# Attention: the next head's loads in quarters over the steps, row sums two steps later in three buffers, constant rows written in place

## The chip, the core and the metric

The kernel runs on one core of a Trainium2 chip. A core has TensorE (matrix products into PSUM), VectorE, ScalarE and GpSimd for element-wise work, and a sync queue (SP) which here issues the DMA transfers of the attention stage. Each of these works through a list of its own in order; they meet at semaphores. The metric is the device time of one execution in microseconds. Before the change it is 2916.81 us, the median of 3 runs (2915.58 to 2920.79).

## The reference

One decoder layer on 2048 tokens of width 1024: a mixer with three branches (attention, pooling, spatial gating), then a mixture of experts. The change touches only the attention branch: 8 heads of 64, causal, with a forgetting term c that is a running sum along the sequence.

```python
s = jnp.einsum('bhqd,bhkd->bhqk', qb, kb).astype(jnp.float32) * scale
s = s + c[:, :, q0:q1, None] - c[:, :, None, :q1]
s = jnp.where(mask, s, -jnp.inf)
p = jax.nn.softmax(s, axis=-1)
outs.append(jnp.einsum('bhqk,bhkd->bhqd', p.astype(vb.dtype), vb))
```

## The kernel before

The program is a row of stages, each a block with a list per engine: projection, attention (`attend`), merging of the branches, output projection, routing, experts. Queries, keys, values and running sums of the attention stage lie in DRAM, written by the projection.

`attend` works head after head. A head has 4 chunks of 512 queries. For each chunk c the keys up to the diagonal are taken in steps of 256 keys, so chunk c has 2(c+1) steps, a head 20 (`PER_HEAD`), the stage 160. Step t of the stage is step t - 20h of head h. In a step TensorE makes transposed scores (`score`), ScalarE takes the exponential and rounds it to a high part (`exponent`), GpSimd subtracts to get the low part, and TensorE multiplies both parts by the values (`weigh`). The values carry a column of ones, so row 64 of the product is the sum of the weights.

The exponential needs the largest score of each query beforehand. The kernel holds its negative form, the least. A *sweep* computes it ahead: 40 pieces per head of 128 queries by up to 512 keys, two pieces per step, `LEAD` = 11 steps ahead of the scores. TensorE makes a piece into one of two PSUM banks, VectorE reduces it to a column (`reduce_piece`), and when a chunk is swept (`sweep_end`) VectorE reduces the columns (`set_least`). The sync queue then stores that least row to DRAM as 512 single numbers, waits until it has landed, and loads it as row 96 of the query tile `q_a` (lines 1059 to 1068). The chunk's first score waits for this load (`least_loaded`).

When a chunk is finished, ScalarE copies the product out (`copy_out`, three steps after the chunk's last step). The sync queue stores the row of sums to DRAM (step +3), waits for it, and loads it back spread over 64 partitions (step +4). VectorE takes the reciprocal in four quarters (steps +5 and +6, `invert`) and multiplies (`scale_out`, step +6), and the sync queue stores the result (step +8). `o_sb`, `sums` and `y_sb` have two buffers each.

The tiles of a head have two buffers. The next head's are loaded whole: three transfers in step 0 (`load_sweep`), four of 512 KB in step 4 (`load_low`), four of 256 KB in step 6 (`load_v`). At the start of the stage head 0's tiles and head 1's sweep tiles are loaded ahead of the loop over the steps. Before that, rows 64 to 96 of the query and key tiles get constants: GpSimd fills small tiles (lines 994 to 1004), VectorE copies them into both buffers (lines 1179 to 1190), and the sync queue waits for `edges_set`.

The order of the work is written out by hand: each list runs over the steps, and in a step each entry stands where the code has it. TensorE's order in loop step t is the scores of step t+1, two sweep pieces, the weighing of step t-1. VectorE's is two reductions, then what falls into the step for each chunk in ascending order.

Of the kernel before, what the change touches and what calls it, by code (L numbers as in the profile page):

```python
# [14 lines left out]
P = 128  # L15
# [885 lines left out]
def attend(nc, ident, scratch, spent=()):  # L901
# [4 lines left out]
    LEAD = 11  # L906
# [34 lines left out]
    with ExitStack() as ctx:  # L941
# [14 lines left out]
        o_sb = [sb(f"o_sb{b}", [HD + 1, CH]) for b in range(2)]  # L956
        sums = [sb(f"sums{b}", [HD, CH]) for b in range(2)]
# [3 lines left out]
        ones_f = sb("ones_f", [P, NT, 1])  # L961
        edge_q, edge_k = sb("edge_q", [P, CH]), sb("edge_k", [P, CH])
# [7 lines left out]
        consts, edges_set = sem("consts"), sem("edges_set")  # L970
        sweep_loaded = [sem(f"sweep_loaded{b}") for b in range(2)]
        low_loaded = [sem(f"low_loaded{b}") for b in range(2)]
        v_loaded = [sem(f"v_loaded{b}") for b in range(2)]
# [3 lines left out]
        o_copied, sum_stored, sum_loaded = sem("o_copied"), sem("sum_stored"), [sem(f"sum_loaded{b}") for b in range(2)]  # L977
# [6 lines left out]
        def _(pool):  # L984
# [9 lines left out]
            make(pool.memset(edge_q[HD:KA, :], 0.0))  # L994
            make(pool.memset(edge_k[HD:KA, :], 0.0))
            make(pool.memset(edge_q[HD:HD + 2, :], 1.0))
            make(pool.memset(edge_k[ROW_M:KA, :], -1.0))
            make(pool.memset(mask_f[:, :], 0.0))
            make(pool.memset(wide_f[:, :], 0.0))
            make(pool.memset(ones_f[:, :, :], 1.0))  # L1000
# [13 lines left out]
        def _(sp):  # L1014
            def load_sweep(h):

                if h >= 2:
                    sp.wait_ge(scored, (h - 1) * PER_HEAD)
                    sp.wait_ge(swept, (h - 1) * 2 * PER_HEAD)
                else:  # L1020
                    sp.wait_ge(edges_set, 8)
                b, rows = h % 2, slice(h * HD, (h + 1) * HD)
                sp.dma_start(q_a[b][0:HD, :].bitcast(F32), scratch["q_rows"][0][rows, :]).then_inc(sweep_loaded[b], 16)
                sp.dma_start(k_a[b][0:HD, :].bitcast(F32), scratch["k_rows"][0][rows, :]).then_inc(sweep_loaded[b], 16)
                sp.dma_start(k_a[b][HD:HD + 2, :].bitcast(F32), scratch["cum"][h]).then_inc(sweep_loaded[b], 16)

            def load_low(h):
                b, rows = h % 2, slice(h * HD, (h + 1) * HD)
                if h >= 2:
                    sp.wait_ge(scored, (h - 1) * PER_HEAD)  # L1030
                sp.dma_start(q_b[b][0:HD, :].bitcast(F32), scratch["q_rows"][0][rows, :]).then_inc(low_loaded[b], 16)
                sp.dma_start(q_b[b][HD:P, :].bitcast(F32), scratch["q_rows"][1][rows, :]).then_inc(low_loaded[b], 16)
                sp.dma_start(k_b[b][0:HD, :].bitcast(F32), scratch["k_rows"][1][rows, :]).then_inc(low_loaded[b], 16)
                sp.dma_start(k_b[b][HD:P, :].bitcast(F32), scratch["k_rows"][0][rows, :]).then_inc(low_loaded[b], 16)

            def load_v(h):
                b = h % 2
                if h >= 2:
                    sp.wait_ge(weighed, (h - 1) * PER_HEAD)
                src = scratch["v"][:, :, :, h, :, :].rearrange("c p n l d -> p c n (l d)")  # L1040
                for c in range(NCH):
                    sp.dma_start(v_one[b][:, c * TPC:(c + 1) * TPC, 0:2 * HD].bitcast(F32), src[:, c]).then_inc(v_loaded[b], 16)

            load_sweep(0)
            load_low(0)
            load_v(0)
            load_sweep(1)
            for t in range(-LEAD, STEPS + 10):
                h, k = divmod(t, PER_HEAD)
                if k == 0 and 0 <= h < HEADS - 1:  # L1050
                    if h > 0:
                        load_sweep(h + 1)
                if k == 4 and 0 <= h < HEADS - 1:
                    load_low(h + 1)
                if k == 6 and 0 <= h < HEADS - 1:
                    load_v(h + 1)
                for n in range(CHUNKS):
# [11 lines left out]
                    if t == last_step(n) + 3:  # L1069
                        sp.wait_ge(o_copied, n + 1)  # L1070
                        sp.dma_start(scratch["row_sums"][n // NCH:n // NCH + 1, cols], o_sb[n % 2][HD:HD + 1, :]).then_inc(sum_stored, 16)
                    if t == last_step(n) + 4:
                        sp.wait_ge(sum_stored, 16 * (n + 1))
                        if n >= 2:
                            sp.wait_ge(y_done, n - 1)
                        sp.dma_start(sums[n % 2][:, :], scratch["row_sums"][n // NCH, cols].partition_broadcast(HD)).then_inc(sum_loaded[n % 2], 16)
# [7 lines left out]
        def _(pe):  # L1084
            def sweep(n):
                h, i, j = piece_of(n)
                b = h % 2
                if n % (2 * PER_HEAD) == 0:
                    pe.wait_ge(sweep_loaded[b], 48 * (h // 2 + 1))
# [10 lines left out]
            def score(t):  # L1100
                h, c, kt = step_of(t)
                b = h % 2
                if t == first_step(h, 0):
                    pe.wait_ge(low_loaded[b], 64 * (h // 2 + 1))
                if t == first_step(h, c):
# [1311 lines left out]
```

## Time and profile before

| | us |
|---|---|
| median of 3 runs | 2916.81 |
| the profiled execution | 2927.89 |
| its span | 2926.2 |
| TensorE busy (share of the span) | 2607.1 (89%) |
| VectorE busy | 1452.0 (50%) |
| ScalarE busy | 1034.6 (35%) |
| GpSimd busy | 978.5 (33%) |
| attention, first and last exponential | 1247.64 and 1815.64 |

A busy time is the sum over the instructions of an engine; matrix products overlap, so a high share of TensorE does not say that it runs at its peak. The profile gives times in microseconds from the start of the span. "SPq" is the sync queue, "PEld" the loading of weights into TensorE. A line such as L1197 is that line of the kernel before.

### The profile page before, as it was taken

To read this page: it belongs to the slowest core of one execution; us is meant where nothing else is said; L and a number is where in the kernel's file an instruction comes from. 1 tells how busy PE (TensorE), PEld (TensorE's weight loads), DVE (VectorE), ACT (ScalarE), POOL (GpSimd) and SP (SyncE) were. 2 spreads that over 40 slices of the span, in tenths; PEclk is the share of its full clock that TensorE was granted. 3 is DMA by queue.
4 is the path that set the end of the run, shared out by engine and by line. 5 is a ranking of instruction groups with operands and counts; after the bars stand their busy time and mean duration, and the time that the engine had idled before them with its cause. 6 is when DMAs were issued, how large, how long until landed. Compare 5 with 4: busy or idle time off the path is not lost. (4 is left out here: it accounts for less than half of the span.)

```text
span 2926.2 us, 36955 instructions
## 1 busy us (share of the span) xinstructions
PE 2607.1 (89%) x11850; PEld 2081.8 (71%) x11850; DVE 1452.0 (50%) x1803; ACT 1034.6 (35%) x1370; POOL 978.5 (33%) x567
## 2 busy tenths in 40 slices
PE   7999998999999999588888887799989948999996
PEld 5877776888888888455555565588768837777774
DVE  5367754431000000246555554676443368888884
ACT  5222312121111111055555555200021117788884
POOL 2211111111121121056565566343242223344443
PEclk9999999999999999689898988899989969999998
DMA  6233321112222221423333330777554329888884
GB/s 184 75 104 101 104 76 47 45 42 72 68 77 70 68 79 61 94 53 73 73 73 73 73 73 19 242 213 216 136 197 169 138 108 372 293 279 261 289 269 100
DMA packets 245519, 377.38 MB, mean 129 GB/s; under 512 B 38064, under 2 KB 154800, under 8 KB 234160
## 3 DMA queue, kind: packets, MB, share of 16 engines
q1 hardware_dynamic: 231904, 334.40, 36.4%
q0 software_dynamic: 13536, 41.96, 5.6%
q8 instruction: 45, 0.74, 0.1%
q14 instruction: 34, 0.28, 0.1%
HBM read 315.21 MB, written 112.46 MB: 146 GB/s over the span
## 5 line engine op out<-in xcount | busy, mean ns | idle before, releaser
L358 PE MATMUL p_main<-hT_hi,p_w_hi 128*128 128x512 f32 x1504 | 607.2, 404 | 0.0
L358 PE MATMUL p_main<-hT_hi,p_w_lo 128*128 128x512 f32 x1504 | 586.7, 390 | 0.0
L358 PE MATMUL p_main<-hT_lo,p_w_hi 128*128 128x512 f32 x1504 | 586.2, 390 | 0.0
L1010 POOL TENSOR_TENSOR at_p_lo<-at_probs,at_p_hi 128x1024 fp32r<-128x1024 f32 (+1 forms) x160 | 348.6, 2192 | 266.4 <-ACT at_p_hi L1161 265.4
L98 POOL TENSOR_TENSOR p_w_hi<-p_w_raw,ones_col 128x1024 fp32r<-128x1024 f32 x49 | 94.2, 1923 | 919.4 <-PE p_main L358 857.3
L358 PEld LDWEIGHTS p_main<-hT_lo,p_w_hi 128*128 128x128 f32 x1504 | 282.8, 188 | 67.2 <-issue 10.5
L358 PEld LDWEIGHTS p_main<-hT_hi,p_w_hi 128*128 128x128 f32 x1504 | 282.8, 188 | 67.0 <-issue 10.7
L358 PEld LDWEIGHTS p_main<-hT_hi,p_w_lo 128*128 128x128 f32 x1504 | 282.6, 188 | 59.7
L1197 DVE TENSOR_REDUCE at_least<-at_a 128x1 f32<-128x512 f32 (+2 forms) x320 | 180.9, 600 | 175.3 <-PE at_a L1094 116.1
L1157 ACT ACTIVATE at_probs<-at_st 128x1024 f32<-128x1024 f32 (+1 forms) x160 | 150.4, 940 | 292.5 <-PE at_st L1118 144.9
L2296 DVE TENSOR_TENSOR ex_in_lo<-ex_raw_in,ex_in_hi 128x1024 fp32r<-128x1024 f32 x184 | 216.8, 1221 | 40.8 <-ACT ex_in_hi L2225 40.5
L888 DVE COPY p_gate_bias_now<-p_gate_bias 128x1 f32 (+1 forms) x24 | 3.6, 153 | 470.4 <-ACT p_arena L669 470.4
L669 ACT ACTIVATE p_arena<-p_main,p_gate_bias_now 128x512 f32<-128x512 f32 x96 | 66.2, 689 | 450.0 <-PE p_main L358 450.0
L2225 ACT CAST ex_in_hi<-ex_raw_in 128x1024 fp32r x184 | 184.5, 1057 | 69.6 <-issue 45.5
L1114 PE MATMUL at_st<-at_q_a,at_k_a 97*128 97x512 f32 (+1 forms) x320 | 137.3, 429 | 68.6 <-DMA at_q_a<-least 68.6
L1384 PE MATMUL me_ps<-me_y_hi,me_w_hi 128*128 128x512 f32 x384 | 151.1, 394 | 29.9 <-DVE me_y_lo L1438 28.6
L1094 PE MATMUL at_a<-at_k_a,at_q_a 66*128 66x512 f32 (+2 forms) x320 | 114.6, 428 | 69.5 <-DVE at_least L1197 47.1
L2168 PE MATMUL ex_ps_h<-ex_in_hi,ex_xT_hi 128*128 128x512 f32 x368 | 153.6, 417 | 10.6 <-DVE ex_xT_lo L2309 10.6
L1211 DVE RECIPROCAL at_sums<-at_sums 64x128 f32<-64x128 f32 x128 | 111.5, 910 | 103.2 <-DMA at_sums<-row_sums 103.2
L1161 ACT CAST at_p_hi<-at_probs 128x1024 fp32r<-128x1024 f32 (+1 forms) x160 | 154.2, 964 | 5.1
L1384 PE MATMUL me_ps<-me_y_hi,me_w_lo 128*128 128x512 f32 x384 | 150.4, 392 | 0.0
L1384 PE MATMUL me_ps<-me_y_lo,me_w_hi 128*128 128x512 f32 x384 | 150.4, 392 | 0.0
(288 smaller groups left out, 5056.9 us busy)
## 6 DMA issues: line engine op xcount, KB each, us to landing
ex_raw_in<-in_w_dram SPq DMA_DIRECT2D x92, 1024.0 KB
ex_raw_out<-in_w_dram SPq DMA_DIRECT2D x46, 1024.0 KB
p_w_raw<-in_w_in_dram SPq DMA_DIRECT2D x49, 512.0 KB, 4.4
branch_gates<-p_arena SPq DMA_DIRECT2D x96, 256.0 KB, 2.1
me_gate<-branch_gates SPq DMA_DIRECT2D x32, 768.0 KB, 7.1
me_w_raw<-in_w_branch_dram SPq DMA_DIRECT2D x16, 768.0 KB, 9.4
me_y_lo<-branch_out SPq DMA_DIRECT2D x12, 1024.0 KB, 10.3
p_arena<-in_x_dram SPq DMA_DIRECT2D x16, 512.0 KB, 4.0
```

The source lines that it names most:

```text
L358: m = nc.tensor.matmul(main[c][:, :], w[b][:, k, :], h[:, k, cols], start=(n == 0), stop=(n == 3 * KD - 1))
L1010: pool.tensor_tensor(p_lo[t % 3][:, :, left:CH], probs[t % 2][:, :, left:CH], p_hi[t % 3][:, :, left:CH], ALU.subtract).then_inc(low, 1)
L1094: m = nc.tensor.matmul(a_ps[n % 2][:, 0:width], q_a[b][0:HD + 2, i * P:(i + 1) * P], k_a[b][0:HD + 2, j * CH:j * CH + width], start=True, ...
L1114: nc.tensor.matmul(st_ps[t % 2][:, u, left:CH], k_a[b][0:KA, keys], q_a[b][0:KA, queries], start=True, stop=False)
L1157: nc.scalar.activation(probs[t % 2][:, :, left:CH], st_ps[t % 2][:, :, left:CH], ACT.Exp, scale=-1.0).then_inc(exped, 1)
L1161: nc.scalar.copy(p_hi[t % 3][:, :, left:CH], probs[t % 2][:, :, left:CH]).then_inc(high, 1)
L1197: dve.tensor_reduce(least[:, chunk % 2, i % TPC, j:j + 1], a_ps[n % 2][:, 0:width], AX.X, ALU.min).then_inc(reduced, 1)
L1211: dve.reciprocal(part, part).then_inc(inverted, 1)
L1384: m = nc.tensor.matmul(ps[bank][:, :], w[u][:, k, :], y[slot][:, k, :], start=(q == 0), stop=(q == 3 * BR_K - 1))
L2168: m = nc.tensor.matmul(h_ps[u][:, :], xs[u][:, k, :], ws[u][:, k, :], start=(n == 0), stop=(n == 3 * KD - 1))
L2225: nc.scalar.copy(in_hi[u][:, k, :].rearrange("p k (h n) -> p k h n", h=2), raw_piece(r, k)).then_inc(in_high, 1)
L2296: dve.tensor_tensor(in_lo[u][:, k, :].rearrange("p k (h n) -> p k h n", h=2), raw_piece(r, k), in_hi[u][:, k, :].rearrange("p k (h n) -> p ...
```

## The change

`LEAD` becomes 12. `o_sb` and `sums` have three buffers (`OUTS`); the waits on them are one chunk looser. Reciprocals come at steps +7 and +8 after a chunk's last step, scaling at +8, the store of the result at +10; the store and load of the row sums stay at +3 and +4.

The next head's tiles are loaded by chunk of 512 columns: sweep tiles in steps 0 to 3 (three transfers each), query low parts in steps 4, 6, 8 and 10 and key low parts in 5, 7, 9 and 11 (two transfers each), values in 12 to 15. They are issued at the end of a step, behind what the queue does for the chunks. Each quarter has a semaphore. Head 0's tiles are loaded in the same quarters ahead of the loop; head 1's sweep tiles now come with steps 0 to 3.

VectorE writes the constant rows straight into the tiles, buffer 0 first; the sync queue waits for that only ahead of the running sums, TensorE ahead of its first sweep piece.

```diff
-    LEAD = 11
+    LEAD = 12
...
-            load_sweep(0)
-            load_low(0)
-            load_v(0)
-            load_sweep(1)
-            for t in range(-LEAD, STEPS + 10):
+            for c in range(NCH):
+                load_sweep(0, c)
+                load_low_q(0, c)
+                load_low_k(0, c)
+                load_v(0, c)
+            for t in range(-LEAD, STEPS + 12):
                 h, k = divmod(t, PER_HEAD)
-                if k == 0 and 0 <= h < HEADS - 1:
-                    if h > 0:
-                        load_sweep(h + 1)
-                if k == 4 and 0 <= h < HEADS - 1:
-                    load_low(h + 1)
-                if k == 6 and 0 <= h < HEADS - 1:
-                    load_v(h + 1)
...
-                        if n >= 2:
-                            sp.wait_ge(y_done, n - 1)
+                        if n >= OUTS:
+                            sp.wait_ge(y_done, n - 2)
...
-                    if t == last_step(n) + 8:
+                    if t == last_step(n) + 10:
                         sp.wait_ge(y_done, n + 1)
...
+                if 0 <= h < HEADS - 1:
+                    if k < 4:
+                        load_sweep(h + 1, k)
+                    elif k < 12 and k % 2 == 0:
+                        load_low_q(h + 1, (k - 4) // 2)
+                    elif k < 12:
+                        load_low_k(h + 1, (k - 4) // 2)
+                    elif k < 16:
+                        load_v(h + 1, k - 12)
...
-            dve.wait_ge(consts, 9)
             for b in range(2):
...
+                dve.memset(q_a[b][HD:KA, :].bitcast(F32), 0.0).then_inc(edges_set[b], 1)
+                dve.memset(k_a[b][HD:KA, :].bitcast(F32), 0.0).then_inc(edges_set[b], 1)
+                dve.wait_ge(edges_set[b], 2)
+                dve.memset(q_a[b][HD:HD + 2, :].bitcast(F32), 1.0).then_inc(edges_set[b], 1)
+                dve.memset(k_a[b][ROW_M:KA, :].bitcast(F32), -1.0).then_inc(edges_set[b], 1)
+                dve.memset(v_one[b][:, :, 2 * HD:2 * HD + 1].bitcast(F32), 1.0).then_inc(edges_set[b], 1)
+                if b == 0:
+                    dve.tensor_copy(ident_r[:, :], ident[:, :]).then_inc(frames_set, 1)
+                    dve.wait_ge(consts, 4)
+                    dve.tensor_copy(mask[:, :], mask_f[:, :]).then_inc(frames_set, 1)
+                    dve.tensor_copy(wide[:, :], wide_f[:, :]).then_inc(frames_set, 1)
...
-                    if t == last_step(n) + 5:
+                    if t == last_step(n) + 7:
                         invert(n, (0, 1))
-                    if t == last_step(n) + 6:
+                    if t == last_step(n) + 8:
                         invert(n, (2, 3))
                         scale_out(n)
```

## Rows read from the trace of the kernel before

**Rows 1.** Waits, 1195 to 1830 us: engine and line <- releaser: total us, times, longest.
```profile
DVE at_sums L1211 <- DMA at_sums<-row_sums: 103.2, 21, 18.0
PE at_st L1114 <- DMA at_q_a<-least: 68.6, 17, 12.3
PE at_a L1094 <- DVE at_least L1197: 47.1, 26, 6.4
```
**Rows 2.** Waits of the sync queue in the same stretch, the longest in total.
```profile
SPq L1068 <- DMA least<-at_least_r: 237.0, 32, 13.2
```
**Rows 3.** Timeline, ScalarE: exponentials of steps 20, 21, 25, 32, 34, 40, 140 (start, duration).
```profile
1319.58 1.02 ACT L1157 ACTIVATE at_probs<-at_st 128x1024 f32<-128x1024 f32 x1 [1.76 <-PE at_st L1118]
1322.93 0.60 ACT L1157 ACTIVATE at_probs<-at_st 128x512 f32<-128x512 f32 x1 [1.25 <-PE at_st L1118]
1332.31 0.60 ACT L1157 ACTIVATE at_probs<-at_st 128x512 f32<-128x512 f32 x1
1367.15 1.02 ACT L1157 ACTIVATE at_probs<-at_st 128x1024 f32<-128x1024 f32 x1 [6.33 <-PE at_st L1115]
1373.19 1.02 ACT L1157 ACTIVATE at_probs<-at_st 128x1024 f32<-128x1024 f32 x1
1390.34 1.02 ACT L1157 ACTIVATE at_probs<-at_st 128x1024 f32<-128x1024 f32 x1 [1.78 <-PE at_st L1118]
1755.36 1.02 ACT L1157 ACTIVATE at_probs<-at_st 128x1024 f32<-128x1024 f32 x1 [1.75 <-PE at_st L1118]
```
**Rows 4.** Timeline of the sync queue, VectorE and TensorE in head 1.
```profile
1336.18 0.43 SPq L1071 DMA_DIRECT2D row_sums<-at_o_sb  x1
1345.72 0.45 SPq L1076 DMA_DIRECT2D at_sums<-row_sums  x1
1348.74 1.76 DVE L1211 RECIPROCAL at_sums<-at_sums 64x128 f32<-64x128 f32 x2 [6.01 <-DMA at_sums<-row_sums]
1351.10 1.39 PE L1094 MATMUL at_a<-at_k_a,at_q_a 66*128 66x512 f32 x2 [5.48 <-DVE at_least L1197]
1355.45 0.39 SPq L1062 DMA_DIRECT2D least<-at_least_r  x1
1363.27 0.23 SPq L1068 DMA_DIRECT2D at_q_a<-least  x1
1365.80 0.50 PE L1114 MATMUL at_st<-at_q_a,at_k_a 97*128 97x512 f32 x1 [4.29 <-DMA at_q_a<-least]
```
**Rows 5.** Timeline of VectorE: the two reductions that follow step 21's exponential.
```profile
1323.16 1.29 DVE L1197 TENSOR_REDUCE at_least<-at_a 128x1 f32<-128x512 f32 x2 [1.48 <-PE at_a L1094]
```
**Rows 6.** Line of the output scaling: durations in ns, least/median/most, first and last start.
```profile
L1217 DVE TENSOR_TENSOR at_y_sb<-at_o_sb,at_sums x32: 682/1360/2682, 1281.3 to 1828.4; 64x512 f32<-64x512 f32 x32
```
**Rows 7.** Timeline of the start of the stage.
```profile
1200.53 0.52 POOL L994 MEMSET at_edge_q<- 33x512 f32 x1 [42.93 <-POOLq L107]
1218.24 0.44 PE L1094 MATMUL at_a<-at_k_a,at_q_a 66*128 66x128 f32 x1 [21.59 <-DMA at_k_a<-cum_parts]
1228.55 0.40 SPq L1062 DMA_DIRECT2D least<-at_least_r  x1
1242.19 0.22 SPq L1068 DMA_DIRECT2D at_q_a<-least  x1
1245.13 0.76 PE L1114 MATMUL at_st<-at_q_a,at_k_a 97*128 97x512 f32 x1 [12.32 <-DMA at_q_a<-least]
```
**Rows 8.** VectorE's groups at the program's start: busy us, mean ns of one, idle before.
```profile
L69 DVE MEMSET head_ones<- 128x128 f32 x1 | 0.2, 165 | 0.8 <-PEq L2404 0.8
L71 DVE MEMSET head_ones<- 64x64 f32 x1 | 0.1, 112 | 0.1
```
**Rows 9.** Windows, 1215 to 1235: busy by engine, TensorE's clock, DMA share, GB/s.
```profile
1215.00:1235.00 20.00, 12.93 (x30) 8.02 (x30) 11.22 (x22) 0.00 (x0) 0.00 (x0) 0.50 1.06 220
```
**Rows 10.** Timeline: an issue at the start of the stage, head 7's chunk 3.
```profile
1222.69 4.69 SPq L1023 DMA_DIRECT2D at_q_a<-qk_hi  x1
1796.08 0.79 PE L1114 MATMUL at_st<-at_q_a,at_k_a 97*128 97x512 f32 x1 [7.69 <-DMA at_q_a<-least]
```

More of the change, by code:

```diff
@@ L955, in attend @@
         p_lo = [sb(f"p_lo{b}", [P, 2, CH], F32R) for b in range(3)]
-        o_sb = [sb(f"o_sb{b}", [HD + 1, CH]) for b in range(2)]
-        sums = [sb(f"sums{b}", [HD, CH]) for b in range(2)]
+        OUTS = 3
+        o_sb = [sb(f"o_sb{b}", [HD + 1, CH]) for b in range(OUTS)]
+        sums = [sb(f"sums{b}", [HD, CH]) for b in range(OUTS)]
         y_sb = [sb(f"y_sb{b}", [HD, CH]) for b in range(2)]
@@ L968, in attend @@
         o_ps = [ctx.enter_context(nc.psum_tensor(f"at_o{b}", [P, CH], F32)) for b in range(2)]
[L970 to L973, printed above, removed]
+        consts, frames_set, edges_set = sem("consts"), sem("frames_set"), [sem(f"edges_set{b}") for b in range(2)]
+        sweep_loaded, low_loaded, v_loaded = ([[sem(f"{n}{b}{c}") for c in range(NCH)] for b in range(2)]
+                                              for n in ("sweep_loaded", "low_loaded", "v_loaded"))
         swept, reduced, least_set = sem("swept"), sem("reduced"), sem("least_set")
@@ L976, in attend @@
         scored, exped, high, low, weighed = sem("scored"), sem("exped"), sem("high"), sem("low"), sem("weighed")
-        o_copied, sum_stored, sum_loaded = sem("o_copied"), sem("sum_stored"), [sem(f"sum_loaded{b}") for b in range(2)]
+        o_copied, sum_stored, sum_loaded = sem("o_copied"), sem("sum_stored"), [sem(f"sum_loaded{b}") for b in range(OUTS)]
         inverted, y_done = sem("inverted"), sem("y_done")
@@ L1027, in load_low @@
-            def load_low(h):
-                b, rows = h % 2, slice(h * HD, (h + 1) * HD)
+                b, rows, cols = h % 2, slice(h * HD, (h + 1) * HD), slice(c * CH, (c + 1) * CH)
+                sp.dma_start(q_a[b][0:HD, cols].bitcast(F32), scratch["q_rows"][0][rows, cols]).then_inc(sweep_loaded[b][c], 16)
+                sp.dma_start(k_a[b][0:HD, cols].bitcast(F32), scratch["k_rows"][0][rows, cols]).then_inc(sweep_loaded[b][c], 16)
+                if h < 2:
+                    sp.wait_ge(edges_set[b], 4)
@@ L1029, in load_low, with load_low_q @@
+                sp.dma_start(k_a[b][HD:HD + 2, cols].bitcast(F32), scratch["cum"][h][:, cols]).then_inc(sweep_loaded[b][c], 16)
+            def load_low_q(h, c):
+                b, rows, cols = h % 2, slice(h * HD, (h + 1) * HD), slice(c * CH, (c + 1) * CH)
                 if h >= 2:
                     sp.wait_ge(scored, (h - 1) * PER_HEAD)
-                sp.dma_start(q_b[b][0:HD, :].bitcast(F32), scratch["q_rows"][0][rows, :]).then_inc(low_loaded[b], 16)
-                sp.dma_start(q_b[b][HD:P, :].bitcast(F32), scratch["q_rows"][1][rows, :]).then_inc(low_loaded[b], 16)
@@ new lines, in load_low_k, with load_v @@
+            def load_low_k(h, c):
+                b, rows, cols = h % 2, slice(h * HD, (h + 1) * HD), slice(c * CH, (c + 1) * CH)
+                if h >= 2:
+                    sp.wait_ge(scored, (h - 1) * PER_HEAD)
+                sp.dma_start(k_b[b][0:HD, cols].bitcast(F32), scratch["k_rows"][1][rows, cols]).then_inc(low_loaded[b][c], 16)
+                sp.dma_start(k_b[b][HD:P, cols].bitcast(F32), scratch["k_rows"][0][rows, cols]).then_inc(low_loaded[b][c], 16)
+            def load_v(h, c):
@@ L1087, in sweep @@
                 b = h % 2
-                if n % (2 * PER_HEAD) == 0:
-                    pe.wait_ge(sweep_loaded[b], 48 * (h // 2 + 1))
+                if j == 0 and i % TPC == 0:
+                    pe.wait_ge(sweep_loaded[b][i // TPC], 48 * (h // 2 + 1))
                 if n >= 2:
@@ L1208, in invert @@
                     if q == 0:
-                        dve.wait_ge(sum_loaded[n % 2], 16 * (n // 2 + 1))
-                    part = sums[n % 2][:, q * P:(q + 1) * P]
+                        dve.wait_ge(sum_loaded[n % OUTS], 16 * (n // OUTS + 1))
+                    part = sums[n % OUTS][:, q * P:(q + 1) * P]
                     dve.reciprocal(part, part).then_inc(inverted, 1)
@@ L1216, in scale_out @@
                     dve.wait_ge(y_stored[n % 2], 16 * (n // 2))
-                dve.tensor_tensor(y_sb[n % 2][:, :], o_sb[n % 2][0:HD, :], sums[n % 2][:, :], ALU.mult).then_inc(y_done, 1)
-            for t in range(-LEAD, STEPS + 8):
+                dve.tensor_tensor(y_sb[n % 2][:, :], o_sb[n % OUTS][0:HD, :], sums[n % OUTS][:, :], ALU.mult).then_inc(y_done, 1)
+            for t in range(-LEAD, STEPS + 10):
                 for n in (2 * (t + LEAD), 2 * (t + LEAD) + 1):
```

59 lines of the change are left out of this document (18 added, 41 removed).

## Prediction

> **What bounds the kernel now.** The attention stage lies between about 1200 and 1830 us of the 2926.2 us span; nothing outside it is edited. I read three views in this order: the waits of the engines in that stretch, the start of each step on ScalarE, and the timeline of one head.
>
> The waits come first [rows 1]. TensorE, which every step needs for scores, sweep pieces and weighing, stands 68.6 us for the row of least scores on its way through DRAM and 47.1 us for VectorE's reductions. VectorE in turn stands 103.2 us for row sums. The sync queue, which works its list strictly in order, spends 237.0 us of the stretch blocked until a least store has landed, 7.4 us for each of the 32 chunks [rows 2].
>
> The second view gives the pace [rows 3]. Steps 0 to 5 of head 1 take 1332.31 - 1319.58 = 12.73 us, steps 14 to 20 take 17.15 us: 11 unstalled steps at 2.72 us, so a head of 20 steps could take 54.3 us. It takes (1755.36 - 1319.58)/6 = 72.6 us. 18.3 us per head are lost.
>
> The third view shows where [rows 4]. The row-sum store of chunk 0 goes out at 1336.18 behind 2 MB of loads for the next head; the load that waits for it is issued at 1345.72, 9.5 us later. VectorE stands 6.01 us for it, in front of the reductions, and TensorE therefore 5.48 us. This makes VectorE late for chunk 3's least row: stored at 1355.45, loadable at 1363.27, used by TensorE at 1365.80 after 4.29 us of waiting. From store to use are 10.35 us. After a stall the steps stay slow: steps 12 and 13 take 6.04 us instead of 5.44.
>
> **The change, part by part.** All sums are made against the profiled execution, 2927.9 us; the median of the timed runs, 2916.8 us, is 11 us lower, and I take the same difference off it.
>
> *Quarters.* The same bytes go out in 32 transfers per head instead of 11, at most three per step. What this removes is the burst: the row-sum store no longer stands behind 2 MB. It adds issues on the sync queue. The nearest row is the row-sum load, whose 64 rows of 2 KB are what a quarter has: 0.45 us [rows 4]. So 32 x 0.45 = 14.4 us per head. With four least round trips of 8.05 us (from the store's issue at 1355.45 to the end of the load's at 1363.50), 32.2 us, and four chunks of row-sum store, load and y store at about 1.3 us (estimated from the issue times 0.43 and 0.45), 5.2 us, the queue has 51.8 us of work per head. Some of it, the quarters issued in steps 0, 8, 10 and 14, lies inside the flight of a least store. So the queue just fits a head of 54 to 62 us, with no room for much more; its cover is that flight, and without it each issue counts in full.
>
> *Row sums two steps later, three buffers.* Store and load keep their steps, inversion comes two steps (5.4 us) later. VectorE's wait was 6.01 us with 9.5 us of flight; with the burst gone and 5.4 us more, I put it at zero. So TensorE's 5.48 us go. Lower bound of the gain: zero, if the load is as late as now; upper bound: the whole 47.1 us of rows 1.
>
> *LEAD 12.* The sweep runs one step earlier, so every least row is due 2.72 us earlier. But its final reduction now falls into the same step as an output scaling, and stands behind it in VectorE's list: `sweep_end` of chunk 3 is step 7 of the head, where `scale_out` of the last head's chunk 3 also is; chunk 2 (step -1) meets chunk 2 of the last head. This takes much of the step back. Counted from the exponential of step 8: the reductions of a step start 0.23 us after the next exponential (1322.93 to 1323.16) and last 1.29 us [rows 3, 5]. In step 6 two reciprocals follow (1.76 us for the pair [rows 4]), which ends 3.25 us after the exponential of step 7, that is at +0.5; then come the reductions of step 7 (+1.8), two reciprocals and one scaling (1.76 and 1.36 us [rows 4, 6], +4.9), and the store at about +5.2. With 10.35 us to use, TensorE has the row at +15.5; at pace it wants it 1.35 us before the exponential of step 12 (1365.80 to 1367.15), at 4 x 2.72 - 1.35 = +9.5. A wait of 6.0 us stays, larger than today's 4.29. For chunk 2 the same count, with the reductions, two reciprocals and the scaling of step 19, gives store +5.2, use +15.6, wanted +15.0: 0.6 us.
>
> What the scaling takes is uncertain: it runs from 0.68 to 2.68 us [rows 6]. The Trainium skill (SBUF — State Buffer, section on the two separate sides) says that a VectorE instruction with two SBUF inputs and a GpSimd instruction that reads SBUF exclude each other for the whole of an instruction. The spread in that row agrees; by the rule a denser GpSimd pushes the scaling to its long end, and the wait of chunk 3 would be 1.3 us longer.
>
> So a head takes 54.3 + 6.0 + 0.6 + about 1 us of slow steps = 61.9 us, 10.7 less than 72.6. I charge this to heads 0 to 6, which load a successor: 75 us. Head 7 has no loads; there the wait of chunk 3 is 7.69 us [rows 10] against 6.0: 2 us. Bounds per head: from 1 (the 5.48 us go, and the queue gives 4 back) to 17.5 (every wait goes).
>
> *Constants in place, head 1's sweep loads out of the front.* The stage starts at 1200.53, where GpSimd makes constants first [rows 7]. VectorE now clears 33 x 2048 itself. No row shows that shape; 128 columns take 165 ns and 64 take 112 [rows 8], hence 59 ns + 0.83 ns per column, 1.76 us each (2.64 us if the first row is scaled by columns). Four give 1207.6, then the cumulative rows can load, and the first sweep piece starts at about 1210 instead of 1218.24. Its reductions, though, stand behind the other buffer's four memsets, to 1215.4 (1222.5 at the upper bound). What decides is the queue: 4.2 MB instead of 5.2 MB lie ahead of the first least store. At 220 GB/s [rows 9] these take 19.1 us from about 1207, to 1226; before they took 23.9 us, to 1234, and the store issued at 1228.55 was loadable at 1242.19, 8 us after that. Now 1234, and TensorE's first score 3 us later, 1237 instead of 1245.13. Gain 8 us, bounds 0 and 12 (the whole idle time of that row).
>
> The sum: 75 + 2 + 8 = 85 us; I take 82, as some heads will have a wait of chunk 2 like today's. That is 2846 us for a profiled execution and 2835 us for the median.
>
> **Rivals.**
> *All waits go.* If a least store flies faster, or VectorE runs ahead of what I count, a head takes 55 us: 7 x 17.6 + 8 + 6 = 137 us, 2780 us. For it: all waits of rows 1 hang on the same few small transfers, and these get an emptier queue. Against it: 15.5 is far above 9.5, and no edit shortens the flight.
>
> *The queue gives half back.* If an issue costs 0.85 us, a mean head's queue work is 51.8 + 32 x 0.4 = 64.6 us, more than the 61.9; with some of it landing ahead of chunk 3's store I price a head at 67 us. 7 x 5.6 + 8 = 47 us, 2870 us. For it: the 237.0 us of blocked queue. Against it: the 0.45 us row.
>
> *The queue becomes the bound: slower.* With more, smaller transfers the ring behind the queue could fill, and an issue then waits for room, as the one at 1222.69 did for 4.69 us [rows 10]. The queue's work reaches today's 72.6 us where the mean issue is 0.45 + 20.8/32 = 1.10 us; with the start's 8 us it decides from about 1.14. At 1.3 us it is 79.0 us per head: 7 x 6.4 - 8 = 37 us slower, 2954 us. Against it: 4.2 MB over 60 us are 70 GB/s, a third of the 220 that the window shows. The Trainium skill (DMA: Bandwidth & Descriptors, rules for kernel authors) speaks for it: few transfers of 1 MiB and more are to be preferred to many small ones. No run here shows a quarter.
>
> *The change doesn't do what it says.* Row sums could still arrive last, because the sync queue is held by the least store of the step before. Then only the start gains: 2909 us.
>
> **Chances.** Forecast 0.50, all waits gone 0.22, half given back 0.17, start only 0.04, queue-bound 0.07. The forecast's own cases run from 2800 to 2860; reaching into both neighbours gives 2775 to 2885, with under two in ten outside. A change under 0.2%, 6 us, can't be told from none: faster 0.91, same 0.02, slower 0.07.
>
> **What would show it.** In the changed profile: VectorE's wait for row sums under 25 us in total, and TensorE's for VectorE under 20; TensorE's wait for least rows still 40 us or more, nearly all of it at the twelfth step of a head, where the final reduction ends directly after an output scaling; exponentials of successive heads 60 to 64 us apart; first score at about 1237; quarter issues of 0.45 to 0.6 us. I am wrong if the wait at step 12 is gone (then the time is near 2780), if a new wait on the quarters stands on TensorE, or if the queue's issues are a microsecond long.

## The result, and the profile after

The change makes the kernel a little faster: 2891.97 us in the median (2889.17 to 2897.35) against 2916.89, a ratio of 0.9901 (0.9883 to 0.992). The forecast was 2835 us with 2775 to 2885 around it, so the sign is right, the size is a third of what was said, and the time lies 7 us above the range. The profiled execution took 2893.5 us, its span 2891.8.

The waits of the attention stage, 1195 to 1830 us, are read first, as before (engine and line, releaser, total us, times, longest):

```profile
DVE at_sums L1213 <- DMA at_sums<-row_sums: 41.1, 11, 13.9
...
PE at_st L1113 <- issue: 68.1, 14, 9.1
PE at_a L1094 <- DVE at_least L1199: 30.4, 35, 7.3
...
PE at_st L1113 <- DMA at_q_a<-least: 5.3, 1, 5.3
...
SPq L1059 <- DMA least<-at_least_r: 217.8, 32, 10.1
SPq L1053 <- DVE at_least_r L1206: 84.4, 22, 9.3
...
SPq L1067 <- DMA row_sums<-at_o_sb: 10.8, 12, 3.1
```

Against [rows 1]: VectorE's wait for row sums falls from 103.2 to 41.1 us. TensorE's wait for least rows stays: 68.1 + 5.3 us here, 68.6 before; most of it is put down to "issue", since the trace names no releaser, but L1113 is the score that needs the row. Against [rows 2]: the sync queue still stands 217.8 us, 6.8 us a chunk, until a least store has landed. TensorE's wait for VectorE falls only from 47.1 to 30.4 us, of which 7.3 us lie at the start, behind the memsets. So of the waits that the change was to remove, the one for row sums is more than halved and TensorE's for VectorE a third smaller, and the one for least rows, which the prediction kept, has become the largest.

Where the time lies within a head is seen from the start of each step's exponential. Means of heads 1 to 6 in us, worked out from the 160 starts on ScalarE's timeline; the last line is the least mean of each stretch that runs of this case reach:

| steps | 0-1 | 2 | 3-4 | 5 | 6-8 | 9-10 | 11 | 12 | 13-15 | 16 | 17-19 | head |
|---|---|---|---|---|---|---|---|---|---|---|---|---|
| before | 5.4 | 2.6 | 4.7 | 5.3 | 9.2 | 13.6 | 8.4 | 4.1 | 7.8 | 2.8 | 8.8 | 72.6 |
| after | 5.4 | 6.0 | 4.9 | 3.7 | 7.5 | 6.7 | 10.7 | 3.8 | 7.6 | 4.1 | 8.6 | 68.9 |
| unstalled | 4.7 | 2.5 | 4.7 | 2.7 | 7.5 | 5.6 | 2.7 | 2.6 | 7.6 | 2.8 | 8.6 | 52.0 |

Steps 5 to 10 give 10.2 us back, 6.9 of them in steps 9 and 10, where the stall for row sums was. Then 2.3 us more are lost in step 11, 3.4 in step 2 and 1.3 in step 16: 7 of the 10.2.

Before's line is of an execution 11 us above its median, so its heads may be up to 1.4 us too long (an estimate, 11 us over 8 heads).

Step 11 ends with the first score of chunk 3. Head 3 of after shows the row on its way (timeline of VectorE, the sync queue, TensorE and ScalarE; start, duration; the exponential of step 8 starts at 1478.46):

```profile
1480.67 1.75 DVE L1213 RECIPROCAL at_sums<-at_sums 64x128 f32<-64x128 f32 x2
1482.45 1.48 DVE L1219 TENSOR_TENSOR at_y_sb<-at_o_sb,at_sums 64x512 f32<-64x512 f32 x1
1483.86 0.15 DVE L1206 TENSOR_REDUCE at_least_r<-at_least 128x4 fp32r<-128x16 f32 x1
...
1484.04 0.39 SPq L1053 DMA_DIRECT2D least<-at_least_r  x1
1485.66 0.59 SPq L1070 DMA_DIRECT2D branch_out<-at_y_sb  x1
1486.35 0.54 SPq L1067 DMA_DIRECT2D at_sums<-row_sums  x1
1492.09 0.22 SPq L1059 DMA_DIRECT2D at_q_a<-least  x1
...
1495.47 0.77 PE L1113 MATMUL at_st<-at_q_a,at_k_a 97*128 97x512 f32 x1 [6.38 <-issue]
```

Two reciprocals and the scaling stand in front of the reduction that sets the row, as the prediction has it; the store goes out 5.6 us after the exponential, the load 8.05 us after the store, the score 3.4 us after the load. For 2.9 us after the store the sync queue goes on issuing; then it stands still until the load.

Step 2 is where VectorE is late. Head 3 again:

```profile
1453.19 1.75 DVE L1213 RECIPROCAL at_sums<-at_sums 64x128 f32<-64x128 f32 x2 [1.79 <-DMA at_sums<-row_sums]
1454.87 1.21 DVE L1199 TENSOR_REDUCE at_least<-at_a 128x1 f32<-128x512 f32 x2
1456.00 1.75 DVE L1213 RECIPROCAL at_sums<-at_sums 64x128 f32<-64x128 f32 x2
1457.78 1.64 DVE L1219 TENSOR_TENSOR at_y_sb<-at_o_sb,at_sums 64x512 f32<-64x512 f32 x1
...
1459.43 2.15 DVE L1199 TENSOR_REDUCE at_least<-at_a 128x1 f32<-128x512 f32 x4
...
1460.15 0.92 PE L1094 MATMUL at_a<-at_k_a,at_q_a 66*128 66x512 f32 x2 [1.99 <-DVE at_least L1199]
...
1464.80 1.03 ACT L1159 ACTIVATE at_probs<-at_st 128x1024 f32<-128x1024 f32 x1 [4.02 <-PE at_st L1114]
```

From 1453.19 VectorE has no gap: what it does for chunk 2's sums (1.75, 1.75 and 1.64 us) stands ahead of four reductions. TensorE waits 1.99 us, and then its clock is lower (windows: their length, then the busy time of TensorE, of its weight loads, of VectorE, ScalarE and GpSimd with counts, TensorE's granted clock, DMA share, GB/s):

```profile
1456.00:1460.00 4.00, 2.13 (x12) 1.40 (x11) 3.96 (x6) 2.54 (x4) 2.88 (x2) 1.00 0.00 2
1460.00:1464.00 4.00, 3.75 (x12) 2.68 (x13) 1.57 (x4) 0.78 (x2) 2.36 (x1) 0.69 0.16 4
```

A granted clock of 0.69 is a mean between 2.4 GHz (1.00) and 1.2 GHz (0.50): a wait of 2 us and the slower products behind it make step 2 last 6.6 us in this head instead of 2.5.

The start of the stage, for [rows 7, 8]:

```profile
1199.13 1.76 DVE L1182 MEMSET at_q_a<- 33x2048 f32 x1 [46.37 <-PEq L107]
...
1209.03 0.45 PE L1094 MATMUL at_a<-at_k_a,at_q_a 66*128 66x128 f32 x1 [13.77 <-DMA at_k_a<-cum_parts]
...
1237.88 0.77 PE L1113 MATMUL at_st<-at_q_a,at_k_a 97*128 97x512 f32 x1 [5.25 <-DMA at_q_a<-least]
...
1240.39 1.02 ACT L1159 ACTIVATE at_probs<-at_st 128x1024 f32<-128x1024 f32 x1 [40.45 <-PE at_st L1117]
```

Last, the DMA groups (KB each, median us from issue to landing):

```profile
at_q_b<-qk_hi SPq DMA_DIRECT2D x32, 128.0 KB, 3.9
at_q_b<-qk_lo SPq DMA_DIRECT2D x32, 128.0 KB, 4.1
...
at_sums<-row_sums SPq DMA_DIRECT2D x32, 128.0 KB, 3.8
branch_out<-at_y_sb SPq DMA_DIRECT2D x32, 128.0 KB, 8.9
```

The result's store took 2.4 us before and lands after 8.9 now. In head 3 it is the third issue that follows behind a least store (1484.04, 1485.66), and lands about when that does. Two of the runs below show that the least store is the cause: with a short one in the same place (e12) the result's store lands after 2.6 us, and with the least store one step later (e4) after 2.3.

### The profile page after: what moved, and what is told of

It reads as the page before. It is cut to its first block and busy times, and to the rows that moved or that the text cites. A ratio compares the mean times of both kernels' runs of the same rounds, so it can differ in the third digit from the quotient of the medians.

```text
span 2891.8 us, 37151 instructions
## 1 busy us (share of the span) xinstructions
PE 2596.8 (90%) x11850; PEld 2075.8 (72%) x11850; DVE 1455.3 (50%) x1795; ACT 1033.8 (36%) x1370; POOL 983.9 (34%) x562
## 5 line engine op out<-in xcount | busy, mean ns | idle before, releaser
L358 PEld LDWEIGHTS p_main<-hT_hi,p_w_hi 128*128 128x128 f32 x1504 | 283.0, 188 | 67.1 <-issue 10.8
L2298 DVE TENSOR_TENSOR ex_in_lo<-ex_raw_in,ex_in_hi 128x1024 fp32r<-128x1024 f32 x184 | 216.8, 1221 | 47.2 <-ACT ex_in_hi L2227 47.1
L1113 PE MATMUL at_st<-at_q_a,at_k_a 97*128 97x512 f32 (+1 forms) x320 | 135.4, 423 | 73.4 <-issue 68.1
L1094 PE MATMUL at_a<-at_k_a,at_q_a 66*128 66x512 f32 (+2 forms) x320 | 113.3, 420 | 45.8 <-DVE at_least L1199 30.4
L2170 PE MATMUL ex_ps_h<-ex_in_hi,ex_xT_lo 128*128 128x512 f32 x368 | 146.9, 399 | 0.0
```

The source lines that it names most:

```text
L358: m = nc.tensor.matmul(main[c][:, :], w[b][:, k, :], h[:, k, cols], start=(n == 0), stop=(n == 3 * KD - 1))
L1094: m = nc.tensor.matmul(a_ps[n % 2][:, 0:width], q_a[b][0:HD + 2, i * P:(i + 1) * P], k_a[b][0:HD + 2, j * CH:j * CH + width], start=True, ...
L1113: nc.tensor.matmul(st_ps[t % 2][:, u, left:CH], k_a[b][0:KA, keys], q_a[b][0:KA, queries], start=True, stop=False)
L2170: m = nc.tensor.matmul(h_ps[u][:, :], xs[u][:, k, :], ws[u][:, k, :], start=(n == 0), stop=(n == 3 * KD - 1))
L2298: dve.tensor_tensor(in_lo[u][:, k, :].rearrange("p k (h n) -> p k h n", h=2), raw_piece(r, k), in_hi[u][:, k, :].rearrange("p k (h n) -> p ...
```

## The experiments

The reading after the result was this. Theory 1: the row of least numbers is late because of VectorE's order, so an earlier reduction brings it all back. Theory 2: the flight of the row, and the sync queue that is blocked by it, sets the head, so that an earlier reduction only meets a later queue. A rival to both for step 2: VectorE's work for the sums comes as one burst, wherever the sums are. Ratios are to runs of before on the same chip. Before's median beside them runs from 2916.89 us (beside after) to 2941.18 us, so ratios from different chips are compared together with the step times of the traces, and their differences are rough.

In what follows +x is the time after an exponential, as the prediction counts it: for chunk 2's row that of step 0, for chunk 3's that of step 8.

**e1: the least row first.** VectorE sets the least rows before the reciprocals and the scaling of the same step.

```diff
                 for n in range(CHUNKS):
                     if t == sweep_end(n):
                         set_least(n)
+                for n in range(CHUNKS):
                     if t == last_step(n) + 7:
```

> The changed kernel (2892 us), but within a step VectorE takes the last reduction of a least row before the reciprocals and the scaling. Theory 1 (VectorE's order holds the row): chunk 3's store goes out 3.1 us earlier (1.76 + 1.4), from 5.6 to about 2.5 us after the exponential of step 8; the wait at step 12 falls from 6.4 to 3.3 us, chunk 2's of 1.1 us goes: 8 x 4 = 32 us, 2860 us. Theory 2 (the sync queue is late because of the quarters' issues): the queue reaches this store only at 4.1 us after that exponential (row-sum store at 1482.60, exponential at 1478.46), so at most 1 us is won per head at step 12 and 1 us at step 6: 2876 us.

0.974 (0.972 to 0.976), heads of 64.3 us. Chunk 2's row is stored at +1.8 us and its wait is gone. Chunk 3's is set at +2.5 instead of +5.6, but stored at +4.1 in the mean (2.9 to 5.4): the sync queue gets there later than the row. Both theories are right in part: step 11 gives back 1.0 us, which is all that Theory 2 allows there, and the heads 4.6 us, the rest of it in steps 0 to 5, 9 and 10.

**e2, e3: row sums sooner.** The row sums are loaded in the step of their store (e2); e3 has e1's edit as well.

```diff
                         sp.dma_start(scratch["row_sums"]..., o_sb[n % OUTS][HD:HD + 1, :]).then_inc(sum_stored, 16)
-                    if t == last_step(n) + 4:
                         sp.wait_ge(sum_stored, 16 * (n + 1))
```

> The changed kernel, but the row sums are loaded in the step of their store, so ahead of the least store of that step and not behind it. Theory (transfers queued behind a least store land only after its 9 us: the result stores take 8.9 us to land where they took 2.4): VectorE's wait of 1.1 to 2.95 us for chunk 2's row sums at step 18 goes in all heads, the stall of TensorE at step 2 (2.0 us and 1.3 us of low clock) with it, and chunk 2's store is about 1.2 us earlier: 7 x 4 = 28 us, 2864 us. Rival (VectorE's burst of two reciprocal pairs and a scaling in steps 18 and 19 makes the stall by itself, with the sums on time): the wait goes, the stall at step 2 stays above 2 us, 2885 us.

> Both edits of e1 and e2 at once. Theory 1 for both: 32 + 28 us less than 2892, that is 2832 us. If the sync queue's lateness caps them: 2860 us or more.

0.9965 (0.9951 to 0.9979) and 0.9874 (0.9852 to 0.9896): each slower than without the edit (heads of 73.2 instead of 68.9 us, and 69.8 instead of 64.3), which no expectation of e2 had. VectorE's wait for sums inside the heads went, but step 2 still lasts 5.2 us, so the burst by itself makes it long. And the queue now waits for each store of sums; in e2 (waits of the sync queue):

```profile
SPq L1059 <- DMA least<-at_least_r: 244.4, 32, 9.2
SPq L1066 <- DMA row_sums<-at_o_sb: 59.0, 32, 3.6
```

59.0 us in place of 10.8, and step 11 grows from 10.7 to 14.3 us: the queue has no room at all. In e2 chunk 3's row is set at +5.5 and stored only at +8.5.

**e4, e5, e6: the parts of the change.** e4 is after with `LEAD = 11`; e5 is before with the three buffers and later sums alone; e6 is after with two buffers and the sums as before.

```diff
# e4
-    LEAD = 12
+    LEAD = 11
# e6
-        OUTS = 3
+        OUTS = 2
...
-                    if t == last_step(n) + 7:
+                    if t == last_step(n) + 5:
# e5, on before
+        OUTS = 3
...
-                    if t == last_step(n) + 5:
+                    if t == last_step(n) + 7:
```

> The changed kernel with LEAD back at 11. Chunk 3's last reduction then stands in step 8 behind the scaling of step 7, two more reductions and a reciprocal pair: store about 8.4 us after the exponential of step 8 instead of 5.6, so 2.8 us more waiting at step 12, and about 1 us more at step 6: 8 x 3.5 = 28 us slower than the change, 2920 us. Rival (the extra step is worth nothing, the scaling takes it all back): 2892 us.

> The kernel before with one part of the change alone: three buffers and the row sums handled two steps later; LEAD 11, whole loads, constants as before. Theory: the stall at steps 8 to 10 of a head comes from inverting too early after a late load; 5.4 us later it shrinks from 9.5 to about 2 us per head, but chunk 3's least store moves behind a reciprocal pair, to 8.4 us after the exponential of step 8 as in e4, so step 12 loses 4 us more: about 3 to 4 us won per head, ratio to before 0.990 to 0.995. Rival (the burst must be spread, or the wait stays): ratio 1.00.

> The changed kernel with the row sums as before: two buffers, inversion two steps earlier; quarters, LEAD 12 and constants of the change. Theory: the sync queue is 5 to 8 us late in steps 2 to 8 of a head (it issues quarters after chunk 2's round trip), so row sums of chunks 3 and 0 arrive after the inversion wants them; VectorE waits for row sums over 100 us in the stage, ratio to before 1.00 or above. Rival (spreading the burst is what cured the wait): ratio 0.99 as in the change.

1.0007 (0.9996 to 1.0019), 1.0022 (1.0008 to 1.0037) and 0.9992 (0.9979 to 1.0005). In e4 chunk 3's row is stored at +8.4 and heads take 75.0 us, so the longer lead is worth 6.1 us a head here, and about 1% of the ratio across chips. In e6 the wait for sums is the largest of VectorE's:

```profile
DVE at_sums L1213 <- DMA at_sums<-row_sums: 137.6, 24, 11.4
```

More than the 103.2 of [rows 1], although the 2 MB of loads no longer go out at once. Neither the quarters with the longer lead (e6) nor the later sums (e5) are worth anything without the other: in e6 the sums are still awaited, in e5 the row of chunk 3 is stored at +9.9. e5 misses its expectation; its rival, 1.00, came. The two also tell where the loss of steps 2 and 16 comes from: with the later sums on before (e5) these steps last 5.2 and 4.0 us, with everything but the later sums (e6) 2.5 and 2.8, as in before.

**e8, e9: VectorE's burst spread.** One reciprocal in each of the steps +7 to +10, scaling at +10, the store of the result at +12; e9 on after, e8 on e1.

```diff
-                    if t == last_step(n) + 7:
-                        invert(n, (0, 1))
-                    if t == last_step(n) + 8:
-                        invert(n, (2, 3))
+                    if last_step(n) + 7 <= t <= last_step(n) + 10:
+                        invert(n, (t - last_step(n) - 7,))
+                    if t == last_step(n) + 10:
                         scale_out(n)
```

> e1, but a chunk's four reciprocals come one per step, at 7 to 10 steps after its last one, the scaling at 10. Theory (two reciprocals and a scaling in one step make VectorE late, and TensorE stalls two steps on): step 2 falls from 4.3 to 5.9 us to 2.6, step 16 from 4.0 to 2.8: 3 us per head, 24 us, ratio to before 0.966. Rival (these stalls come from something else): 0.974.

> The changed kernel with one edit: a chunk's reciprocals one per step (7 to 10 steps after its last), the scaling at 10; the last reduction of a least row stays behind them in its step. Theory (two reciprocals and a scaling in a step make VectorE late): the stalls at steps 2 and 16 go (4.5 us per head), and the least row of chunk 3 stands behind one reciprocal alone, 0.9 us later than in e8: ratio to before about 0.974. Rival (e8's gain over e1 needs the least row first): ratio 0.98 or above.

0.9709 (0.9693 to 0.9726) and 0.9743 (0.9722 to 0.9763). Step 2 lasts 2.5 us and step 16 2.8 in both: the rival for step 2 holds. e9 alone gives 5.0 us per head, among them 4.8 in steps 2 and 16 and 1.2 in step 11, as chunk 3's row no longer has a scaling in front of it (set at +2.4), while step 5 loses 1.6. Step 11 still lasts 9.5 us in both.

**e7, e10: a calmer queue.** e7 is e1 with two quarters each of query and key moved to steps 12 and 13 and the values to 16 to 19, so that less is issued ahead of chunk 3's row. e10 is e8 with that, and the sync queue's least rows ahead of its other work in a step.

```diff
-                    elif k < 12 and k % 2 == 0:
+                    elif k < 8 and k % 2 == 0:
                         load_low_q(h + 1, (k - 4) // 2)
...
+                    elif k in (12, 13):
+                        load_low_q(h + 1, k - 10)
+                        load_low_k(h + 1, k - 10)
```

> e1, but no quarter is issued while chunk 3's least row is on its way: the low quarters of chunks 2 and 3 move from steps 8 to 11 to steps 12 and 13, the values to steps 16 to 19. Store to use of chunk 3's row took 10.35 us before the change and takes 12.5 us with it. Theory (transfers queued around the small ones lengthen them): back to about 10.7 us, the wait at step 12 falls by 2 us per head: 16 us less than e1, ratio to before 0.9685. Rival (the flight varies by itself): 12.5 us, ratio 0.974 as in e1.

> e8 with the quarters of e7 (none while chunk 3's row is on its way), and in each step the sync queue takes the least rows ahead of row sums and results. In e8 VectorE has chunk 3's row 1.7 us after the exponential of step 8, but the queue stores it at 4.6 us. Theory (the queue's list holds it): stored at about 2 us, 2.5 us less at step 12 in each head: 18 us less than e8, ratio to before 0.965. Rival (flight time takes it back): 0.971.

0.9793 (0.9766 to 0.982) and 0.9726 (0.9704 to 0.9747), neither better than what it was built on (heads of 64.0 us, 64.3 in e1; 62.5, 61.2 in e8). Store to use stays at 12.1 us in e7, and in e10 the row is set at +1.8 and stored at +4.1. So the order of the issues is not what makes the flight long; what they left open is whether the flight is long because of the other transfers or by its own shape.

**e11: another shape of store.** The least numbers lie as 128 partitions x 4, and the store writes each of 512 numbers to a place of its own. Here VectorE transposes blocks of 32 x 32, so that 16 runs of 128 bytes are stored in four transfers. The rest is e8.

```diff
-                            sp.dma_start(scratch["least"][n // NCH, cols].rearrange("(t p) -> p t", p=P),
-                                         least_r[:, n % 2, :].bitcast(F32)).then_inc(least_stored, 16)
+                            rows = scratch["least"][n // NCH, cols].rearrange("(t b i) -> b t i", b=4, i=32)
+                            for b in range(4):
+                                sp.dma_start(rows[b], least_t[32 * b:32 * b + TPC, n % 2, :]).then_inc(least_stored, 16)
...
+                dve.transpose(least_t[:, n % 2, :], least_r[:, n % 2, :].bitcast(F32)).then_inc(least_set, 1)
```

> e8, but VectorE turns the 128 x 4 least numbers in 32 x 32 blocks, so that the store to DRAM goes out as 16 runs of 128 bytes in four transfers and not as 512 single numbers. Theory (the flight of the single numbers, 8 to 10 us of 11 to 12.5 from store to use, is what is left at step 12): store to use about 6 us, no wait at steps 6 and 12, heads of 55 to 56 us; the first head gains about 12 us: 55 us less than e8, ratio to before 0.952. Rival (the flight is the cost of a DRAM write and its receipt, whatever its form): ratio 0.971 as in e8.

0.9411 (0.9391 to 0.9431), better than expected: 2767.1 us against 2941.2 of before on that chip, with heads of 54.0 us. It beats both kernels. In head 1:

```profile
1310.36 0.17 DVE L1211 TENSOR_REDUCE at_least_r<-at_least 128x4 fp32r<-128x16 f32 x1
1310.57 0.21 DVE L1213 STREAM_TRANSPOSE at_least_t<-at_least_r 128x32 f32<-128x32 f32 x1
...
1311.70 1.27 SPq L1056 DMA_DIRECT2D least<-at_least_t  x4
...
1314.86 0.38 SPq L1061 DMA_DIRECT2D at_q_a<-least  x1
```

The transposition costs 0.21 us, the load follows the store after 3.16 us. The mean of the 32 chunks is 3.1 us, in after 9.2. The waits of the stage:

```profile
DVE at_sums L1222 <- DMA at_sums<-row_sums: 13.0, 2, 9.0
...
PE at_a L1096 <- DVE at_least L1204: 16.7, 14, 7.5
...
SPq L1061 <- DMA least<-at_least_t: 5.3, 4, 3.4
```

No wait of TensorE for a least row is left, and the queue's 217.8 us have become 5.3. The pages' count of packets tells the shapes apart, first after, then e11:

```profile
DMA packets 257136, 377.40 MB, mean 131 GB/s; under 512 B 40416, under 2 KB 157152, under 8 KB 248864
```

```profile
DMA packets 241266, 377.41 MB, mean 136 GB/s; under 512 B 24544, under 2 KB 141280, under 8 KB 232992
```

Under 512 bytes there are 15,872 fewer, which is 32 chunks x (512 - 16). The turned store also reads from 16 partitions instead of 128 and is four transfers instead of one; which of these shortens the flight, beside the number of runs, was not tested apart. The Trainium skill (DMA: Bandwidth & Descriptors, Rules for kernel authors) says that a transfer whose last dimension isn't contiguous becomes one descriptor per element, and advises to rearrange it; this count agrees.

**e12, e13: the turned store alone.** e11 has the spread burst too. e12 is after with the turned store only; e13 is before with it.

> After, with only the least rows turned before their store (four stores of 128-byte runs instead of one of 512 single numbers); VectorE's order and its reciprocals stay as in after. If the prediction missed by the flight of the least rows and by VectorE's bursts, each for itself, the flight goes and the bursts stay: no TensorE wait for a least row, steps 11 to 12 at about 8 us, step 2 still about 6 us and step 16 about 4 us, heads 58 to 60 us (54.3 and about 4.7 for the two bursts), ratio 0.965 to 0.970. If the bursts hurt only because the late row makes TensorE idle and its clock fall, step 2 falls to about 3 us as well, heads are at 55 us and the ratio is under 0.952.

> Before, with only the least rows turned before their store. What the prediction gave for the lead (6.0 us at step 12) goes without the lead; the wait for the row sums (about 100 us in the stage) and the stall at steps 8 to 10 are untouched, so heads of 65 to 67 us, ratio 0.98 to 0.985: then the change's parts are still worth 1.3% and more behind a short flight. If instead the stall at steps 8 to 10 was SP's queue standing behind the slow store, it goes too: heads 55 to 58 us, ratio under 0.965, and the change is worth little once the flight is short.

0.9564 (0.954 to 0.9587) and 0.9642 (0.9621 to 0.9662). Means of heads 1 to 6, as above:

| steps | 0-1 | 2 | 3-4 | 5 | 6-8 | 9-10 | 11 | 12 | 13-15 | 16 | 17-19 | head |
|---|---|---|---|---|---|---|---|---|---|---|---|---|
| e12 | 4.7 | 5.1 | 4.8 | 2.8 | 7.5 | 6.3 | 4.1 | 3.5 | 7.7 | 4.3 | 8.7 | 59.3 |
| e13 | 5.4 | 2.6 | 4.7 | 2.7 | 10.4 | 9.4 | 2.9 | 2.6 | 9.3 | 2.8 | 8.6 | 61.3 |
| e11 | 4.7 | 2.5 | 4.8 | 2.7 | 7.5 | 5.7 | 2.7 | 4.0 | 8.0 | 2.8 | 8.7 | 54.0 |

In e12 the long flight is gone (3.6 us from store to load for chunk 3; TensorE waits 8.1 us in all for least rows) and the bursts stay, as the first of its expectations says. Its ratio is better than that one gave: heads 0 and 7 gain more than the 9.6 us of the others (56.1 us instead of 71.6; 50.1 instead of 61.4 from the first to the last exponential of head 7). Its step 2 shows what the burst costs and what the clock adds. Windows in head 4 (first two), where the step lasts 4.6 us, and in head 5 (last two), where it lasts 6.1:

```profile
1472.00:1475.00 3.00, 1.50 (x7) 0.90 (x8) 2.79 (x7) 2.55 (x3) 2.41 (x2) 1.00 0.01 1
1475.00:1478.00 3.00, 3.00 (x19) 2.52 (x18) 1.13 (x2) 1.34 (x2) 1.57 (x1) 1.00 0.54 141
...
1532.00:1535.00 3.00, 1.25 (x5) 0.73 (x5) 2.97 (x6) 2.51 (x3) 2.40 (x3) 0.88 0.01 1
1535.00:1538.00 3.00, 3.00 (x10) 2.06 (x10) 0.38 (x2) 0.04 (x1) 2.00 (x1) 0.55 0.42 124
```

The burst is the same, and TensorE waits 1.67 and 1.64 us for it; where the clock stays at 1.00 step 2 loses 2.1 us (4.6 - 2.5), where it falls to 0.55, near the lower of its two levels, another 1.5. Why it falls behind the one and not behind the other, the rows do not show.

e13's ratio is just under the bound of its second expectation, but its heads, 61.3 us, lie between the two. The wait at step 11 is gone without a longer lead (2.9 us), and of the stall of steps 6 to 10 3.0 us went with the blocked queue; 6.7 us of it stay (19.8 against 13.1 unstalled). There the round trip is shorter still:

```profile
1350.37 1.25 SPq L1065 DMA_DIRECT2D least<-at_least_t  x4
1352.51 0.21 SPq L1070 DMA_DIRECT2D at_q_a<-least  x1
```

Behind a short flight the change is still worth 0.9564 / 0.9642 = 0.992, and with the spread burst 0.9411 / 0.9642 = 0.976, the first on one chip, the second across two, both without an interval.

## Why the prediction was wrong, step by step

*Start: right.* First score at 1237.88 (1237 said), first sweep piece at 1209.03 (about 1210), 33 x 2048 cleared in 1.76 us (1.76 by the line through 64 and 128 columns, not the 2.64 of the bound). The first exponential is 7.25 us earlier; 8 were said.

*Quarters: about right in the price, and right in "no room for much more".* Nearly all issues take 0.43 to 0.61 us, 0.57 in the mean where the queue's sum took 0.45 (3.9 us a head; the forecast does not hang on it). e2 shows what one more blocking wait costs. The queue-bound rival did not come about: the query quarters land in about 4 us, and the queue stands for least stores, not for room. The Trainium skill (DMA: Bandwidth & Descriptors, Rules for kernel authors) advises to coalesce many small transfers into a large one, which spoke for that rival; these runs don't bear it out, as e11 even makes one transfer into four and gains, with 15,872 fewer packets.

*Row sums: the cover was right, "zero" was not.* The 5.48 us of TensorE at steps 8 to 10 went (steps 9 and 10: 13.6 to 6.7 us). Of the 41.1 us that VectorE still waits, 26.1 lie in and behind the last head, where no reduction is left to be late (3.40, 13.87 and 8.85); the rest are eight waits of 1.06 to 2.95 us. But under 25 and, for TensorE, under 20 were said, and both are missed (41.1 and 30.4). The unpriced thing is the work itself: reciprocals and scaling, moved by two steps, still come as a burst, which now meets the reductions of steps 2 and 16. That is the first failed step: the prediction moved this work and gave its cost in the new place no term. It took 3.5 and 1.3 us per head where the sum had 0. e5 brings these losses about by the later sums alone, and e9 takes them away by spreading the burst.

*LEAD 12: the place right, the flight too short.* The store of chunk 3's row lies at +5.6 in all heads but one (5.2 said), behind the scaling, and there is a wait at the twelfth step. (Its rows add up to 3.28, not 3.25, after step 7's exponential; nothing hangs on that.) From store to use it is 12.1 us in the mean of heads 1 to 7 and not 10.35, 8.6 from store to load and 3.5 from load to use (8.0 and 2.4 in the same means of before). That the quarters around it lengthen it is not borne out: e7, which moved some away, did not shorten it, and e5, which has none, has 11.6. Why it grew stays open. This is the second failed step: the sum carried the 10.35 us of one head over unchanged, and step 11 is 8.0 us longer than unstalled where 6.0 were said (TensorE's wait in it is 6.4 to 8.0 us, and slower products follow, as the 0.77 us at 1495.47 in head 3 against 0.40 at 1482.88); for chunk 2 it is 1.0 instead of 0.6. The scaling itself moved little: its median went from 1360 to 1612 ns, the most from 2682 to 2782. The Trainium skill (SBUF — State Buffer, Who interferes with whom) says that a VectorE instruction with two SBUF inputs contends with a GpSimd instruction that reads SBUF; the spread of the scalings, 682 to 2782 ns, fits that, but no run here sets it apart.

*The sum.* Over the unstalled 52.0 us the prediction had 9.9 us of losses (54.3 of pace, so 2.3, then 6.0, 0.6 and 1). Measured over it, column by column: step 11 8.0, step 2 3.5, step 16 1.3, step 12 1.2, steps 9 and 10 1.1, step 5 1.0, steps 0 and 1 0.7, 3 and 4 0.2: 17.0 us, 7.1 more. Of these 7.1 the bursts of steps 2 and 16 are 4.8 and step 11 is 2.0; the other terms nearly cancel (4.2 us where 2.3, 0.6 and 1 were said).

*Heads 0 and 7: not the same as the others.* Head 0 was charged 10.7 us and gave 0.3, head 1 lost 1.3, head 7 was to give 2 and lost 1.1. In head 0 the second chunk's score stands 9.11 us at 1252.66, though its row's load was issued at 1244.00. The profile names no releaser. It comes with the longer lead: steps 0 and 1 of head 0 take 14.3 us in after and 9.3 in e4, and with the turned store (e11) 4.7. With `LEAD` = 12 the next chunk's least store is issued 0.26 us behind this load, in e4 1.9 us behind it; and among the trace's single packets the load's one packet of 2 KB (1245.53) starts behind the store's 495 of 4 bytes (from 1245.17). For the head's first load (1234.88) the order is the other way round (1235.72, 1236.07), and it is used after 3.0 us. So most likely this load landed behind that store; no run changes the order of the two alone.

*From the profile to the median.* Up to the last exponential the traces show 28.9 us gained of the 82 (7.25 at the start, 23.8 in heads 2 to 6, 2.1 lost in heads 0, 1 and 7). The prediction took before's 11 us between profile and median off again; after's profile lies only 1.5 us above its median. So 34.4 us between the profiles, 5.5 of them behind the attention stage, are 24.9 in the median.

*The rivals.* "All waits go" said that the waits hang on the same few small transfers, and was set aside since "no edit shortens the flight". The change did not shorten it, and the edit that does, with the burst spread as well (e11), has heads of 54.0 us, the 54.3 of the pace; without the spreading (e12) they stay at 59.3, so the waits hang on the bursts too. "The queue gives half back" has a time of 2870 us, nearer than the forecast, but by a mechanism (long issues) that was not there. "Start only", 2909 us, is nearer still, and falls with heads 2 to 6, which gain 4 to 7 us each.

## What to carry to other kernels

Where a row goes through DRAM and back, look at the shape of its store first: here 2 KB in 512 runs took about 9 us from store to load, in 16 runs about 3, for a transposition of 0.21 us. Change such a shape before the schedule around it is tuned. A queue that waits in order for a landing makes all that stands behind it late, so parts of a schedule can be worth nothing alone and something together. And when work is moved to where its data are ready, count it where it arrives: 5 us of VectorE in two steps stall TensorE there.

## What the hardware showed that was not expected

A store of 2 KB as 512 single numbers held the queue for 6.8 us a chunk, with 9.2 us from its issue to the load behind it in the mean; as 16 runs of 128 bytes these were 3.1 us in e11 and 2.7 in e13. Transfers issued right behind it landed late: the result's store after 8.9 us, with the turned store in the same place (e12) after 2.6. And waits of the same length could cost 2.1 or 3.6 us: in e12 the granted clock stayed at 1.00 behind TensorE's wait of 1.67 us in head 4 and fell to 0.55 behind that of 1.64 us in head 5.
